# Attention probabilities with their two disjoint halves added before the transposes

### What does this kernel compute?

```python
qi = jnp.arange(BLOCK)[:, None]
kj = jnp.arange(2 * BLOCK)[None, :]
in_band = (kj > qi) & (kj <= qi + BLOCK)
...
    logits = jnp.einsum('bqkgd,bskd->bkgqs', qblk, kblk).astype(jnp.float32) * scale
    valid = in_band & (kj >= BLOCK - blk * BLOCK)
    logits = jnp.where(valid, logits, -jnp.inf)
    m = jnp.maximum(jnp.max(logits, axis=-1, keepdims=True), sink)
    p = jnp.exp(logits - m)
    denom = jnp.sum(p, axis=-1, keepdims=True) + jnp.exp(sink - m)
    probs = (p / denom).astype(vblk.dtype)
    return jnp.einsum('bkgqs,bskd->bqkgd', probs, vblk)
```

### What was edited?

After the exponentials, GpSimd adds the previous-block half of each probability row onto the own-block half, and only the sum (128x128 for each head) is normalised, transposed and split into parts. The transposes of a step go from eight to four, the copies behind them from 1024 to 512 columns. The own-block values multiply the joined probabilities. GpSimd then multiplies the transposed joined parts by the 0/1 mask of the previous block, and these masked parts multiply V_previous - V_own (v_step), which GpSimd, ScalarE and VectorE make once, before the first step. The product with the values is still four matmuls, in the order joined, then masked.

```diff
@@ -94,6 +94,7 @@
         qu = sbuf("qu", [P, HEADS, T], F32R)
         kk = sbuf("kk", [P, KVH, 2, HALO + T], F32R)
         vv = sbuf("vv", [P, TILES, KVH, 2 * HD], F32R)
+        v_step = sbuf("v_step", [P, BLOCKS, KVH, 2 * HD], F32R)
         ua_hi = sbuf("ua_hi", [P, KT, T], F32R)
         ua_lo = sbuf("ua_lo", [P, KT, T], F32R)
         conv = sbuf("conv", [P, KT, T])
@@ -146,7 +147,16 @@
         m_hi, m_lo = h_hi[:, :, 0:T], h_lo[:, :, 0:T]
-        pt_hi_flat, pt_lo_flat = (a[:, :, :, :].rearrange("p s h n -> p (s h n)") for a in (pt_hi, pt_lo))
+        PREV, JOINED = 0, 1
+        pt_hi_flat, pt_lo_flat = (a[:, JOINED, :, :].rearrange("p h n -> p (h n)") for a in (pt_hi, pt_lo))
+        part_steps = prob[:, 0, :, :].rearrange("p h k -> p (h k)")[:, 0:BLOCKS * KVH * 2 * HD]\
+            .rearrange("p (b g d) -> p b g d", b=BLOCKS, g=KVH)
+        full_steps = prob[:, 1, :, :].rearrange("p h k -> p (h k)")[:, 0:BLOCKS * KVH * HD]\
+            .rearrange("p (b g d) -> p b g d", b=BLOCKS, g=KVH)
         zeros = qu[:, 0:2, :]
@@ -157,8 +167,8 @@
         ring_ps = ctx.enter_context(nc.psum_tensor("ring_ps", [P, RING, HALF], F32))
         side_ps = ctx.enter_context(nc.psum_tensor("side_ps", [P, 4, HALF], F32))
         s_ps = side_ps[:, 0:2, :].rearrange("p k n -> p (k n)").rearrange("p (h k) -> p h k", h=UNIT_HEADS)
-        pt_flat, q_flat, o_flat = side_ps[:, 0:2, :].rearrange("p k n -> p (k n)"), side_ps[:, 2, :], side_ps[:, 3, :]
-        pt_ps = pt_flat.rearrange("p (s h n) -> p s h n", s=2, h=UNIT_HEADS)
+        pt_flat, q_flat, o_flat = (side_ps[:, k, :] for k in (0, 2, 3))
+        pt_ps = pt_flat.rearrange("p (h n) -> p h n", h=UNIT_HEADS)
         q_ps = q_flat.rearrange("p (c n) -> p c n", n=P)
         o_ps = o_flat.rearrange("p (h n) -> p h n", h=UNIT_HEADS)
         k_ps = o_flat[:, 0:TILES * P].rearrange("p (t n) -> p t n", n=P)
...
@@ -463,10 +479,8 @@
                 pe.wait_ge(scores_used, min(u + 2, STEPS))
                 if u > 0:
                     pe.wait_ge(pt_lo_ready, u)
-                for side in range(2):
-                    for head in range(UNIT_HEADS):
-                        ins = nc.tensor.transpose(pt_ps[:, side, head, :], prob[:, u % 2, head, side * P:(side + 1) * P],
-                                                  ident[:, :])
+                for head in range(UNIT_HEADS):
+                    ins = nc.tensor.transpose(pt_ps[:, head, :], prob[:, u % 2, head, 0:P], ident[:, :])
                 ins.then_inc(pt_transposed, 1)
             def values(u):
@@ -475,12 +489,16 @@
                 if u == 0:
                     for n in range(TILES):
                         pe.wait_ge(bank_free[(USE_KV + n) % RING], (USE_KV + n) // RING + 1)
+                    pe.wait_ge(steps_ready, 1)
                 if u > 0:
                     pe.wait_ge(o_added, u)
                 for n in range(4):
-                    side, pt = n // 2, (pt_lo, pt_hi)[n % 2]
-                    ins = nc.tensor.matmul(o_flat, vv[:, b + side, g // 2, :],
-                                           pt[:, side, :, :].rearrange("p h n -> p (h n)"), start=n == 0, stop=n == 3)
+                    side, pt = (JOINED, PREV)[n // 2], (pt_lo, pt_hi)[n % 2]
+                    v = vv[:, b + 1, g // 2, :] if side == JOINED else v_step[:, b, g // 2, :]
+                    if n == 2:
+                        pe.wait_ge(pt_masked, 2 * u + 2)
+                    ins = nc.tensor.matmul(o_flat, v, pt[:, side, :, :].rearrange("p h n -> p (h n)"),
+                                           start=n == 0, stop=n == 3)
                 ins.then_inc(o_ready, 1)
             def attention(unit):
@@ -642,6 +660,11 @@
                      bank(USE_KV + n)[:, KVH * HD:2 * KVH * HD].rearrange("p (g d) -> p g d", g=KVH))\
                     .then_inc(v_hi_ready, 1)
+            def steps_hi():
+                act.wait_ge(steps_full, 1)
+                copy(v_step[:, :, :, 0:HD], full_steps).then_inc(steps_hi_ready, 1)
             def k_hi():
                 act.wait_ge(k_transposed, 1)
@@ -669,8 +692,9 @@
             def normalise(u):
                 k = u % 2
                 act.wait_ge(rden_ready, u + 1)
+                act.wait_ge(joined, u + 1)
                 for head in range(UNIT_HEADS):
-                    ins = nc.scalar.activation(prob[:, k, head, :], prob[:, k, head, :], ACT.Copy,
+                    ins = nc.scalar.activation(prob[:, k, head, 0:P], prob[:, k, head, 0:P], ACT.Copy,
                                                scale=rden[:, k, head:head + 1])
                 ins.then_inc(probs_ready, 1)
@@ -769,6 +793,8 @@
                     q_hi((now - Q - 7) // 2)
                 if now == CONV:
                     gate_sigmoids(0, 1)
+                if now == CONV + 1:
+                    steps_hi()
                 for u in range(STEPS):
                     behind = now - scores_after(u)
                     if behind == 4:
@@ -881,6 +907,11 @@
                                     k_ps[own, :, :], f32(kk[own, g, 0, :]).rearrange("p (t n) -> p t n", n=P))
                 ins.then_inc(k_ready, 1)
+            def steps_lo():
+                dve.wait_ge(steps_hi_ready, 1)
+                minus(v_step[:, :, :, HD:2 * HD], full_steps, f32(v_step[:, :, :, 0:HD])).then_inc(steps_ready, 1)
             def q_lo(n):
                 half, t = divmod(n, TT)
@@ -1069,6 +1100,8 @@
                 if now in (Y + 2, Y + 3):
                     merged_lo(1, now - Y - 2)
                 weights_lo(now + AHEAD - 1)
+                if now == CONV + 2:
+                    steps_lo()
                 if last in (Q + SLABS - 1, Q + 2 * SLABS - 1):
                     for t in range(TT):
                         rotate_q(TT * ((last - Q) // SLABS) + t)
@@ -1115,6 +1148,35 @@
                 pool.wait_ge(squares_summed, count)
                 nc.gpsimd.tensor_tensor(dst, dst, power[:, :], ALU.pow).then_inc(ready, 1)
+            def value_steps():
+                for n in range(TILES):
+                    pool.wait_ge(bank_free[(USE_KV + n) % RING], (USE_KV + n) // RING + 1)
+                nc.gpsimd.tensor_tensor(part_steps, f32(vv[:, 0:BLOCKS, :, :]), f32(vv[:, 1:BLOCKS + 1, :, :]),
+                                        ALU.subtract).then_inc(steps_parted, 1)
+                pool.wait_ge(steps_parted, 1)
+                nc.gpsimd.tensor_tensor(full_steps, part_steps[:, :, :, 0:HD], part_steps[:, :, :, HD:2 * HD],
+                                        ALU.add).then_inc(steps_full, 1)
+            def join(u):
+                k = u % 2
+                pool.wait_ge(exp_done, u + 1)
+                nc.gpsimd.tensor_tensor(prob[:, k, :, 0:P], prob[:, k, :, 0:P], prob[:, k, :, P:2 * P], ALU.add)\
+                    .then_inc(joined, 1)
+            def mask_parts(u):
+                sees = mask[:, BLOCKS, 0:P].unsqueeze(1).broadcast_to([P, UNIT_HEADS, P])
+                if u == 0:
+                    pool.wait_ge(consts_loaded, N_CONSTS)
+                if u > 0:
+                    pool.wait_ge(o_ready, u)
+                for part, ready in ((pt_hi, pt_hi_ready), (pt_lo, pt_lo_ready)):
+                    pool.wait_ge(ready, u + 1)
+                    nc.gpsimd.tensor_tensor(part[:, PREV, :, :], f32(part[:, JOINED, :, :]), sees, ALU.mult)\
+                        .then_inc(pt_masked, 1)
             def output_left(t):
                 col = slice(t, t + 1)
                 pool.wait_ge(y_mean_ready, t + 1)
@@ -1131,6 +1193,12 @@
             for n, t in enumerate(TILE_ORDER):
                 pool.wait_ge(x_mean_ready, n + 1)
                 inverse_root(n + 1, x_rstd[:, t:t + 1], x_mean[:, t:t + 1], eps[:, :], x_rstd_ready)
+            value_steps()
+            join(0)
+            for u in range(STEPS):
+                if u + 1 < STEPS:
+                    join(u + 1)
+                mask_parts(u)
             for t in range(TT):
                 output_left(t)
             for t in range(TT):
```

More of the change, by code:

```diff
@@ L223, in build @@
         rden_ready = sem("rden_ready")
+        steps_parted = sem("steps_parted")
+        steps_full = sem("steps_full")
+        steps_hi_ready = sem("steps_hi_ready")
+        steps_ready = sem("steps_ready")
+        joined = sem("joined")
         probs_ready = sem("probs_ready")
@@ L227, in build @@
         pt_lo_ready = sem("pt_lo_ready")
+        pt_masked = sem("pt_masked")
         o_ready = sem("o_ready")
```

### What did one profiled run look like?

The page is one execution under the profiler, slowest core; times in us unless marked ns, Lnnn a source line. Parts: engine busy times, 40 slices in busy tenths (PEclk is TensorE's granted clock), DMA queues, the critical chain, the costliest instruction groups (busy, mean ns, idle before and its releaser), DMA issues.

```text
span 300.8 us, 4379 instructions; the slowest of 8 cores (298.7 to 300.8 us)
## 1 busy us (share of the span) xinstructions
PE 289.6 (96%) x1657; PEld 253.0 (84%) x1657; DVE 229.1 (76%) x391; ACT 174.8 (58%) x293; POOL 4.8 (2%) x20
## 2 busy tenths in 40 slices
PE   4899999999999999999999999999999999999992
PEld 2779988879999999999999988888888888888881
DVE  1587747997989598989798989999995548646615
ACT  2568536546486768686666676955975443533420
POOL 1100000000000000000000000000000000000001
PEclk9799999999999999999999999999999999999998
DMA  6997662564545433334444444344468564453003
GB/s 119 303 325 270 252 200 89 163 248 150 223 158 170 139 142 139 143 139 160 147 169 169 167 157 156 142 139 145 161 255 270 169 249 150 143 212 135 0 0 141
DMA packets 8516, 51.22 MB, mean 170 GB/s; under 512 B 1328, under 2 KB 1456, under 8 KB 2864
## 3 DMA queue, kind: packets, MB, share of 16 engines
q1 hardware_dynamic: 8352, 50.95, 49.0%
q10 hardware_dynamic: 144, 0.00, 0.0%
HBM read 49.90 MB, written 1.05 MB: 169 GB/s over the span
## 4 chain that ended last, share of the span: by engine, by line
PE 85%; DVE 7%; DMA 4%; ACT 1%; issue 1%; DVEq 0%; SPq 0%; POOLq 0%; POOL 0%; ACTq 0%
PE ring_ps L348 27%; PE ring_ps L339 22%; PE ring_ps L325 15%; PE side_ps L348 7%; DMA w_raw<-weights 4%; PE ring_ps L425 3%; PE side_ps L457 3%; PE side_ps L482 2%; DVE w_lo L812 2%; PE side_ps L468 2%; DVE att L809 1%; DVE qu L812 1%; DVE kk L812 1%; PE ring_ps L391 1%; PE side_ps L382 1%
## 5 line engine op out<-in xcount | busy, mean ns | idle before, releaser
L606 ACT ACTIVATE w_hi<-w_raw 128x1024 fp32r<-128x1024 f32 x90 | 93.8, 1055 | 63.6 <-PE ring_ps L348 35.1
L812 DVE TENSOR_TENSOR w_lo<-w_raw,w_hi 128x1024 fp32r<-128x1024 f32 x90 | 108.8, 1221 | 19.0 <-ACT w_hi L606 18.3
L339 PE MATMUL ring_ps<-h_both,w_hi 128*128 128x512 f32 x192 | 69.3, 398 | 0.0
L348 PE MATMUL ring_ps<-w_hi,h_both 128*128 128x512 f32 x176 | 55.8, 392 | 0.0
L339 PE MATMUL ring_ps<-h_both,w_lo 128*128 128x256 f32 x192 | 49.8, 280 | 0.0
L325 PE MATMUL ring_ps<-h_both,w_hi 128*128 128x258 f32 x256 | 46.1, 281 | 0.0
L339 PEld LDWEIGHTS ring_ps<-h_both,w_hi 128*128 128x128 f32 x192 | 35.8, 188 | 6.5
L325 PEld LDWEIGHTS ring_ps<-h_both,w_hi 128*128 128x128 f32 x256 | 39.3, 188 | 0.3
L348 PEld LDWEIGHTS ring_ps<-w_hi,h_both 128*128 128x128 f32 x176 | 33.0, 188 | 6.8
L339 PEld LDWEIGHTS ring_ps<-h_both,w_lo 128*128 128x128 f32 x192 | 36.3, 189 | 1.3
L325 PE MATMUL ring_ps<-h_both,w_lo 128*128 128x258 f32 x128 | 36.1, 282 | 0.0
(11 more groups left out here) (122 smaller groups left out, 400.0 us busy)
## 6 DMA issues: line engine op xcount, KB each, us to landing
w_raw<-weights SPq DMA_DIRECT2D x44, 1024.0 KB, 5.1
x_rows<-x SPq DMA_DIRECT2D x2, 512.0 KB, 8.4
w_raw<-weights SPq DMA_DIRECT2D x2, 512.0 KB, 10.5
out<-zc SPq DMA_DIRECT2D x4, 256.0 KB, 2.1
zc<-x SPq DMA_DIRECT2D x1, 512.0 KB, 14.0
prob<-g_post SPq DMA_DIRECT2D x1, 512.0 KB, 7.0
mask<-masks SPq DMA_DIRECT2D x1, 384.0 KB, 9.2
rope<-tables SPq DMA_DIRECT2D x1, 192.0 KB, 6.6
```

Of the source, the lines that this page charges most:

```text
L339: ins = nc.tensor.matmul(dst, w, moving, start=kt == 0 and n == 0, stop=kt == KT - 1 and n == 1)
L348: ins = nc.tensor.matmul(dst, left[:, kt, cols], w[:, a, :], start=kt == 0 and n == 0, stop=kt == KT - 1 and n == 2)
L606: return nc.scalar.activation(dst, src, ACT.Copy)
L812: return nc.vector.tensor_tensor(dst, a, b, ALU.subtract)
```

### How long did it take before?

| what | value |
|---|---|
| time, median of 3 | 302.08 us (301.52 to 302.17) |
| profiled execution, slowest core | span 300.8 us |
| cores | 298.7 to 300.8 us, granted clock 0.990 to 1.000 |
| busy share of the span | PE 96%, PEld 84%, DVE 76%, ACT 58%, POOL 2% |
| busy from 105 to 180 us (75 us of the attention) | PE 75.00, DVE 66.72, ACT 51.28, POOL 0.00 us; granted clock 1.00 |
| chain that ended last | PE 85%, DVE 7%, DMA 4%, ACT 1%, issue 1% |
| mean HBM rate | 169 GB/s |

### What did the forecast say?

The prediction took TensorE alone to bound the attention, busy 75.00 of 75 us. Removing four transposes a step gave 302.08 - 3.5 = 298.6 us, other terms counting nothing; it predicted 298.7 us, range 297.6 to 300.8.

### What happened to the run time?

Run time went down by 0.94%.

| | before | changed |
|---|---|---|
| time, median of 4 | 302.12 us (301.52 to 303.45) | 299.63 us (299.14 to 300.49) |
| spans of the eight cores in the profiled execution | 298.7 to 300.8, median 299.35 us | 296.5 to 298.2, median 297.0 us |
| busy from 105 to 180 us: PE, DVE, ACT, POOL | 75.00, 66.72, 51.28, 0.00 us | 75.00, 73.22, 47.60, 25.42 us |

The ratio of the two times is 0.9906, with a 95% interval of 0.9879 to 0.9932: the changed kernel is 2.5 us faster, under one per cent but clear of the noise.

The account below looks back on a forecast made before the run.

Parts of the forecast that it names:

- four of eight transposes gone: In each attention step on TensorE: eight transposes take 0.87 us, four 0.44; times eight steps, 3.5 us less.
- The halved copies on ScalarE and VectorE: Behind the transposes: pt_hi copy and pt_lo subtraction shrink from 1.03 and 1.23 us to about half; counted as nothing.
- The GpSimd detour "with 3 us spare": Join over 2 us early; masks end near 118.9 and 120.2, values begin at 123.18, so TensorE does not wait.
- The length of a pass: GpSimd's 128x512 join or mask pass: about 1.2 us, four times the 292 ns of a 128x128 pass.
- The way to a slower kernel: GpSimd and VectorE block each other at the memory: VectorE 15.5 us a step, 313 us, near 308 if half overlaps; slower 0.12.
- A later wait for weights: Behind the attention: the saved time could be given back partly to a later wait for weights; no size given.

### Why was the prediction nearly right?

The prediction was 298.7 us (297.6 to 300.8), from 302.08; measured were 299.63 us, from 302.12. It foresaw 3.4 us less, and 2.5 came. Both differences have the same sign: 3.5 us were summed for the transposes, 0.5 of them did not come, and 0.56 went to a wait for GpSimd.

**The main cause: four of eight transposes gone from a TensorE that sets the pace.** That step was right. With nothing but those four transposes left out of the kernel before, TensorE's period of four units fell from 14.06 to 13.70 us, exactly as in the changed kernel, its attention stretch (from the first scores to the matmul behind the last values) from 126.32 to 123.30 us, and the time to 299.95 us. The halved copies on ScalarE and VectorE were counted as nothing, and that was right too: the kernel with full-size copies has the same period. (ScalarE did not idle, as the prediction put it; it was busy 51.28 of the 75 us. Nothing hangs on that.)

**The size of that term was off.** It was put at 8 x 0.44 = 3.5 us, half of the 0.87 us that eight transposes took. From start to start eight took 0.79 us and four take 0.35, so 0.44 us a step did go; that half of 0.87 gives the same figure is luck, as half of 0.79 is 0.40. But in the six steps that lie in the convolution's units the matmuls behind the transposes took 0.08 us more, in the changed kernel as, on most cores, in the one with only fewer transposes and in the one without GpSimd passes. So 3.02 us came, 0.5 less. The prediction had no term for this, and what makes it is open. A kernel with another number of transposes in each step lost 0.08 us behind 4, 0.05 behind 6 and 0.01 or less behind 5 and 7; but with four in every step, six of 24 cores had two steps without the loss, so the number alone does not decide.

**The GpSimd detour "with 3 us spare" is the step that failed.** The detour is GpSimd's join of the two halves and its two masks behind the transposes. It was read in one steady step, where it held (masks done at 119.85, needed at 122.43 us). In the last step VectorE's work is different, and pt_lo, which the second mask reads, comes closer to the values. Timelines of the changed kernel for that step, GpSimd first, then VectorE:

```profile
197.21 1.30 POOL L1177 TENSOR_TENSOR pt_hi<-pt_hi,mask 128x512 fp32r<-128x512 f32 x1 [8.44 <-ACT pt_hi L624]
200.47 2.21 POOL L1177 TENSOR_TENSOR pt_lo<-pt_lo,mask 128x512 fp32r<-128x512 f32 x1 [1.96 <-DVE pt_lo L838]
```

VectorE's, and below them the gate multiplication of the same place before:

```profile
197.36 1.70 DVE L835 TENSOR_TENSOR gates<-gates 128x512 f32<-128x512 f32 x1
...
199.71 0.68 DVE L838 TENSOR_TENSOR pt_lo<-side_ps,pt_hi 128x512 fp32r<-128x512 f32 x1
200.31 1.22 DVE L838 TENSOR_TENSOR w_lo<-w_raw,w_hi 128x1024 fp32r<-128x1024 f32 x1
```

```profile
199.76 0.69 DVE L809 TENSOR_TENSOR gates<-gates 128x512 f32<-128x512 f32 x1
```

GpSimd's first mask holds up VectorE's gate multiplication (1.70 us in place of 0.69), so pt_lo is late; then VectorE's w_lo holds up the second mask (2.21 us in place of 1.30), which ends at 202.68, and TensorE, which could have gone on at about 202.30 (0.23 us behind the matmul at 202.07, as those before it), goes on at 202.73, and the matmul after that follows 0.34 us later in place of 0.23. This costs 0.56 us. Two experiments isolate it: without GpSimd passes, and with all passes but no wait of TensorE for the masks, the last values took 0.91 us in place of 1.47, and the kernels took 298.71 and 299.23 us. That the blocking made the last mask late, rather than the mask's own 1.3 us, is read from these rows; no run separated the two. An estimate from them: with an unhindered second mask it would end at 200.47 + 1.30 = 201.77 us, and with an unhindered gate multiplication, 1.0 us earlier, at about 201.7, both before 202.30. By this estimate either blocking alone would have cost TensorE nothing, and it took the two.

**The length of a pass** was estimated at 1.2 us from a 128x128 pass of 292 ns. Unhindered passes of 128x512 took 1.30 us, which is near enough. The second mask took 2.28 us on average, since a w_lo was running when it was issued.

**The way to a slower kernel** named GpSimd and VectorE holding each other up, with 3 x 1.2 us a step added to VectorE. The mechanism is real: VectorE was busy 73.22 of 75 us, and 65.91 in the same kernel without GpSimd passes. But in a period of 13.70 us that is 7.31 / 75 x 13.70 = 1.3 us, not 3.6, as the passes overlap work that reads PSUM and keeps its length, and stand still themselves while a w_lo runs. VectorE ended at 98% busy, and the blocking by itself cost TensorE nothing: with all passes kept but TensorE's wait for the masks left out, the stretch was 123.30 us, as without any pass. How near that way lay is shown by one run with three more passes a step: 322.02 us.

**A later wait for weights** did not come. From the end of the attention to the end of the kernel both took the same: 300.8 - 206.10 = 94.7 us and 298.2 - 203.31 = 94.9 us on the profiled cores.

### What carries over to other kernels?

When an engine sets the pace, its removed instructions are worth about their start-to-start time (here 3.0 of 3.5 us), and what the others take over is free as long as its result comes early enough in every step; check the first and last steps, not only a steady one. Before giving elementwise work to an idle GpSimd, count how many VectorE instructions with both operands in SBUF will meet its passes: here each lost up to 1.1 us, nearly a pass of 1.3, whatever its size, and a pass lost 1.0 us in return. An engine at 98% busy that does not yet set the pace is a warning for the next change, even when this one is faster.

### What was not expected of the hardware?

TensorE's matmuls kept two slightly different paces at the same granted clock of 1.00: the 16 matmuls of the unit behind the transposes took 2.86 us in the kernel before and 2.91 us in the changed one. The pace did not go evenly with the number of transposes ahead of them, and on some cores 2.86 us also came behind four. And three more GpSimd passes a step cost 22 us where 8 were expected; an addition of four numbers on VectorE can take 1.25 us, in place of 0.16, when passes follow each other without a gap.
